# Prompt state recurrence of a Mamba-2 mixer: one fused VectorE instruction per head of 64 columns

### Which function is being tuned?

```python
    st = jnp.einsum('bcsgn,bcsgrp->bcgrpn', Bm, xw).astype(jnp.float32)
    chunk_decay = jnp.exp(a_cs[:, :, -1])

    def step(h, inp):
        d, s = inp
        return d[..., None, None] * h + s, h

    h_last, h_prev = lax.scan(step, h0.astype(jnp.float32),
                              (jnp.moveaxis(chunk_decay, 1, 0), jnp.moveaxis(st, 1, 0)))
    y_off = jnp.einsum('bcqgn,cbgrpn->bcqgrp', Cm, h_prev) * jnp.exp(a_cs)[..., None]
```

### Which lines change?

For each chunk, the product of the state with the decays (256 columns, one instruction) and the sum with the increment (256 columns, another one) become four instructions, one for each head, of the form (in * scalar) + in, with the head's decay as a column of scalars and the increment read from PSUM. They are issued back to back, and the last raises the semaphore that the next chunk and ScalarE wait for. The wait for TensorE's increments now stands ahead of all of the chunk's work.

```diff
             if c == 3:
                 dve.wait_ge(act_done, ('ST0', u))
-            e.tensor_tensor(dst.rearrange("p (h d) -> p h d", h=4), src.rearrange("p (h d) -> p h d", h=4),
-                            cd[:, 4 * g:4 * g + 4, un.part.c0 + c].unsqueeze(2).to_broadcast([128, 4, 64]), ALU.mult).then_inc(dve_done.up(('Sd', u, c)), 1)
             dve.wait_ge(mm_done, ('dS', u, c // 2 * 2))
-            dve.wait_ge(dve_done, ('Sd', u, c))
-            e.tensor_tensor(dst, dst, k.of(('dS', u, c // 2 * 2))[:, c % 2 * 256:(c % 2 + 1) * 256], ALU.add).then_inc(
-                dve_done.up(('S', u, c), *([('out', ('dS', u, c - 1))] if c % 2 else [])), 1)
+            ds = k.of(('dS', u, c // 2 * 2))
+            for hh in range(4):
+                hs = slice(hh * 64, (hh + 1) * 64)
+                cc = un.part.c0 + c
+                i = e.scalar_tensor_tensor(dst[:, hs], src[:, hs], cd[:, 4 * g + hh, cc:cc + 1], ds[:, c % 2 * 256 + hh * 64:c % 2 * 256 + (hh + 1) * 64], ALU.mult, ALU.add)
+            i.then_inc(dve_done.up(('S', u, c), *([('out', ('dS', u, c - 1))] if c % 2 else [])), 1)
```

### What did one profiled run look like?

How to read it: one execution, slowest core, us unless ns; L and a number is a source line. 1 busy time by engine, 2 the same in 40 slices (tenths; PEclk the granted TensorE clock), 3 DMA queues, 4 the chain that set the end, 5 groups by cost and what they waited for, 6 DMA issues and landing times.

```text
span 2515.0 us, 37391 instructions; the slowest of 8 cores (2508.8 to 2515.0 us)
## 1 busy us (share of the span) xinstructions
PE 2268.6 (90%) x13042; PEld 1116.6 (44%) x13042; DVE 1158.2 (46%) x1972; ACT 975.6 (39%) x1715; POOL 604.8 (24%) x563
## 2 busy tenths in 40 slices
PE   6999899998799999979999888888876699999996
PEld 2444444444244444434554444444443355455453
DVE  2121577777522421254221478888885322422136
ACT  2110578786211211153110467666762211311124
POOL 2000265554110000000000257666651110000000
PEclk9999899999899999999999999999988799999998
DMA  9656224434684756478456326555454862563432
GB/s 170 85 69 92 56 28 50 42 36 59 119 97 52 98 71 80 64 159 181 63 68 82 100 52 124 116 118 124 105 113 109 161 78 41 78 90 51 69 42 76
DMA packets 242085, 217.99 MB, mean 87 GB/s; under 512 B 50320, under 2 KB 212592, under 8 KB 241776
## 3 DMA queue, kind: packets, MB, share of 16 engines
q0 software_dynamic: 202640, 131.39, 43.1%
q1 hardware_dynamic: 39264, 84.22, 10.8%
HBM read 306.81 MB, written 40.15 MB: 138 GB/s over the span
## 4 chain that ended last, share of the span: by engine, by line
PE 74%; DVE 12%; ACT 6%; issue 5%; DMA 2%; SPq 1%; POOL 0%; DVEq 0%; ACTq 0%; POOLq 0%
PE bank L339 74%; DVE sb_xn L1150 1%; DVE sb_arena L1150 1%; DVE sb_arena L1332 1%; ACT sb_arena L913 1%; ACT sb_arena L877 1%; DMA sb_arena<-xT 1%; DVE sb_arena L1423 1%; DVE sb_arena L1310 1%; DVE sb_arena L1346 1%; DVE sb_arena L1336 1%; DVE sb_arena L1224 1%; DVE sb_arena L1414 1%; DVE sb_arena L1532 1%; ACT sb_arena L839 1%
## 5 line engine op out<-in xcount | busy, mean ns | idle before, releaser
L339 PE MATMUL bank<-sb_xn,sb_wsl 128*128 128x512 bf16 (+1 forms) x4912 | 977.5, 356 | 23.2 <-DVE sb_arena L1346 14.1
L339 PEld LDWEIGHTS bank<-sb_xn,sb_wsl 128*128 128x128 bf16 x4912 | 446.7, 99 | 508.5 <-issue 78.6
L339 PE MATMUL bank<-sb_arena 128*128 128x512 bf16 (+4 forms) x3192 | 480.3, 298 | 34.9 <-DVE sb_arena L1532 7.4
L339 PE MATMUL bank<-sb_arena,sb_wsl 128*128 128x512 bf16 (+1 forms) x2336 | 466.2, 354 | 41.7 <-DVE sb_arena L1423 18.4
L339 PEld LDWEIGHTS bank<-sb_arena 128*128 128x128 bf16 (+1 forms) x3192 | 250.1, 99 | 240.1 <-issue 56.8
L1160 DVE TENSOR_TENSOR sb_arena<-bank,sb_arena 128x512 bf16<-128x512 f32 (+1 forms) x220 | 134.2, 612 | 478.9 <-PE bank L339 477.2
L339 PEld LDWEIGHTS bank<-sb_arena,sb_wsl 128*128 128x128 bf16 x2336 | 214.4, 100 | 274.0 <-issue 60.2
L780 ACT ACTIVATE sb_arena<-bank 128x512 f32<-128x512 f32 (+1 forms) x220 | 116.8, 533 | 505.0 <-PE bank L339 473.2
L339 PE MATMUL bank<-sb_xn,sb_arena 128*128 128x512 bf16 (+1 forms) x1488 | 290.7, 348 | 2.1 <-DVE sb_xn L1150 2.0
L759 ACT ACTIVATE sb_arena<-sb_arena 128x512 bf16<-128x512 f32 (+1 forms) x200 | 100.1, 556 | 316.6 <-DVE sb_arena L1170 259.4
L339 PEld LDWEIGHTS bank<-sb_xn,sb_arena 128*128 128x128 bf16 x1488 | 134.4, 98 | 144.9 <-issue 7.9
(11 more groups left out here) (153 smaller groups left out, 1999.6 us busy)
## 6 DMA issues: line engine op xcount, KB each, us to landing
sb_wsl<-w_gu POOLq DMA_DIRECT2D x25, 1024.0 KB, 17.6
sb_wsl<-w_in POOLq DMA_DIRECT2D x40, 512.0 KB, 11.6
sb_arena<-ssm SPq DMA_DIRECT2D x32, 512.0 KB, 4.5
o_ssm_s<-sb_arena SPq DMA_DIRECT2D x32, 512.0 KB, 2.7
sb_arena<-w_gu POOLq DMA_DIRECT2D x13, 1024.0 KB, 17.1
sb_wsl<-w_d POOLq DMA_DIRECT2D x9, 1024.0 KB, 14.4
sb_wsl<-w_in POOLq DMA_DIRECT2D x32, 256.0 KB, 13.3
hscr<-sb_arena SPq DMA_DIRECT2D x4, 2048.0 KB, 10.6
```

Source lines behind the costliest of these rows:

```text
L339: return e.matmul(out, l, r, start=start, stop=stop)
```

### How long did it take before?

| | before |
|---|---|
| time, median of 2 runs | 2527.6 us (2514.93 to 2540.26) |
| the profiled execution's own time | 2516.56 us |
| its span, slowest core | 2515.0 us (cores 2508.8 to 2515.0) |
| TensorE matmul busy | 2268.6 us, 90% |
| VectorE busy | 1158.2 us, 46%, 1972 instructions |
| ScalarE busy | 975.6 us, 39% |
| GpSimd busy | 604.8 us, 24% |
| the chain that ended last | TensorE 74%, VectorE 12%, ScalarE 6%, issue 5% |

### Did it help?

New time over old: 1.0076, so slower.

The kernel became slower: the ratio of its time to that of the kernel before is 1.0076, with a 95% interval of 1.0046 to 1.0106. The profiled execution took 2530.95 us, against 2516.56 us before, and its slowest core 2529.4 us against 2515.0. (The medians over all executions, 2548.76 us after and 2553.36 us before, hold disturbed ones in differing number; the ratio leaves those out.) The forecast was 2510 us and a gain of about 0.3%.

What follows compares the result with a forecast made beforehand. TensorE paces the first mixer; in the second, VectorE (84.09 busy) and TensorE (82.39) rarely rest. From 2516.6 us, 8 to 9 off in the second and 0 to 2 in the first gave 2507, stated as 2510, range 2496 to 2530.

Steps and rivals of the forecast that it cites:

- The price of the fused instructions: Mixer state units: 0.20 us between starts, 0.27 to the end, a chunk near 0.97 us, a unit 3.9.
- The rival that it named for a loss: Small three-operand instructions don't overlap, 0.33 us each; a unit costs 5.7 us, kernel near 2528; no separate chance given.
- The step that failed: Second mixer: of 16 to 20 us saved on VectorE, 8 to 9 were to reach the kernel's end.
- the lines' share of the chain of waits: Second mixer, 1450 to 1600 us: two lines hold 7.9%, 12 us of 150; a quarter gone is 3 us.
- the saving of all 16 units alike: Second mixer: 1.0 to 1.3 us saved a unit, 16 to 20 us over the stage.
- the first mixer's saving: First mixer, where TensorE sets the pace: about 0.7 us a unit, nobody waits for it; adds 0 to 2 us.

### Why was the prediction wrong?

The forecast was a gain of 7 to 10 us (2507 us, stated as 2510); the kernel became slower by 0.76% (0.46 to 1.06%).

**The price of the fused instructions was right.** It was put at 0.20 us between starts, 0.27 us for one, 3.9 us a unit of four chunks. Measured: 0.19, 0.27 to 0.28 and 3.78 us, against 5.25 before. The rival that it named for a loss, that small instructions with three operands don't overlap and take 0.33 us each, didn't occur; that the 2528 us given for it lie near the measured 2531 is chance.

**The step that failed is the one from VectorE's saved time to the end of the kernel.** It took the lines' share of the chain of waits, 7.9%, and let a quarter of it go, as if all else on VectorE kept its length. But in this kernel the length of a VectorE instruction with two SBUF inputs depends on what GpSimd is at. The profile before showed it: the first decay product took 1.26 us beside GpSimd where others took 0.56, and the sample product 1.07 us where the 256-column sum beside it took 0.43. The prediction used the first of them only as a gain, and never asked what VectorE would meet if it came earlier. It also counted the saving of all 16 units alike. Half of them are worked out in steps whose length they don't set: with the fused form in those units alone such a step took 26.62 us at a clock of 0.94 and 29.15 at 0.82, against 26.62 and 29.17 before, and most of the 1.1 us saved on the states became a longer wait of VectorE for TensorE (2.85 us in place of 1.98).

**The main cause.** In each step of the second mixer that has sample output on VectorE, a sum and a product of 256 columns, both with all inputs in SBUF, follow one another with 0.1 us between. In the kernel before, the sum started 0.23 us ahead of a GpSimd instruction. In the changed kernel it starts 0.42 us behind it; it waits, and GpSimd's next instruction, the build of the diagonal conv weights, 3.79 us long, gets in ahead of the product. The product then stands for 3.65 us in place of 1.07, in six steps. What turned the order is that GpSimd's start moved by the full 1.47 us that the states saved, while VectorE lost 0.65 of them on the sample's first conv products, which came beside another GpSimd instruction. What a step with it should cost can be added up from the timeline: 1.47 saved on the states, 0.65 lost on those conv products (1.76 us in place of 1.11), 0.47 on the sum, 2.58 on the product, in all 2.23 us longer; measured, 28.46 us became 30.68. The six steps together grew from 170.8 to 184.4 us, by 13.6, where the whole core grew by 14.0. In the seventh such step, where GpSimd has no weights to build, the product took 0.43 us, and the step was 1.0 us shorter than before. The first step of the stage gained 0.6 us and the last 1.9, and the six in between lost 4.4, of which below.

Five runs carry it. With only the product's operand moved to PSUM, it took 0.42 us inside the same GpSimd instruction, and the changed kernel went from 1.0076 of the time before to 0.9975 (0.9946 to 1.0004); up to 0.65 us a step of that the edit might also give in the kernel before, which wasn't run. With the fused form only in the units whose states share a step with the product, the kernel was as slow as with the whole change, 1.0071; with it only in the other units, which are as many, 0.9999 (0.9978 to 1.0019). With the GpSimd instruction split in four the product was back at 1.07 us and the step at 28.1, while in the kernel before the split was worth nothing (1.0014, 0.9981 to 1.0048).

The Trainium skill, page "SBUF — State Buffer", section "Who interferes with whom", says that a VectorE instruction with two SBUF inputs contends with a GpSimd instruction that reads SBUF, that the shared ports are an exclusive lock and the order of issue decides who waits, and that an instruction with at most one SBUF input stays clear, outside the modes that use both pairs of ports. The traces agree: 3.65 us behind an instruction of 3.79, and 0.42 us with one input in PSUM. The conv products that took 1.76 us in place of 1.11 are tensor_scalar instructions with one tensor input in SBUF; the same section names that operation among those that can enter such a mode, and whether they did is in no row here.

**A second loss, which the forecast also left out, is TensorE's clock.** The steps in between, of equal work, took 25.5 us at a granted clock of 1.00, 26.6 at 0.94, 28.0 at 0.88, 29.2 at 0.82 (all in the kernel before) and 30.0 at 0.77. Six such steps took 169.4 us after, 165.0 before. In the changed kernel TensorE stood for 5.88 us at the end of a step with the product, and its next eight matmuls of 512 columns took 3.62 us, at the 1.2 GHz level; before it stood for 2.29 us there, and the eight shown took 1.89. With the GpSimd instruction split it stood for 3.31 us, the eight took 3.52 us, and the six steps 174.3 us, which is where that run's gain went: it stayed at 1.0053 (1.0020 to 1.0085), not under 1 as I had expected. VectorE's gain there had made one longer wait out of two: before, TensorE stood for 1.78 us in the middle of the step and 2.29 at its end; in that run 0.31 and 3.31. The Trainium skill, page "TensorE: Matmul & The Clock Gate", section "HAM oscillation — how this bites in real kernels", tells of a matmul kernel in which waits between bursts send the array back to half its clock each time. The rows agree for the longer waits: behind 5.88 us the matmuls took 0.45 us each, against 0.24 at the full level, and in the first 6 us of the step that follows the clock was at the lower level in six steps of six, as it was behind 3.31 us. Behind the 2.29 us of the kernel before it was so in three of six.

That the longer wait causes the loss is not shown, and two runs speak against its being the only cause. With the fused form only in the units of the steps in between, TensorE's waits in the steps with the product were those of the kernel before (1.77 and 2.28 us), and still the six steps took 168.8 us, as four of them had a clock of 0.82 or 0.88, where the kernel before had three. And with the product's operand in PSUM four cores of one execution took 167.8 us and four 171.7, with equal steps ahead. Some 4 us in six steps thus hang on where the clock's falls happen to land, and no run here held the clock fixed. When the old arrival time was restored with extra fused instructions the product went back to 1.07 us, but the kernel stayed at 1.0022 (0.9986 to 1.0058), with 169.5 us for those steps.

**That nobody waits for the first mixer's saving was right.** Its marks moved by less than 1 us in all.

### What carries over to other kernels?

Before making VectorE faster beside a busy GpSimd, list the VectorE instructions behind the change that read two SBUF operands (and others whose length varies between equal instances), and see which GpSimd instruction each would meet if it came a microsecond earlier. GpSimd may start earlier too: what counts is the difference between the two. Two things kept the product from standing behind the whole long instruction here: one operand in PSUM, and the GpSimd instruction cut into pieces. Ask for each kind of step who sets its length, before a saving is counted in all of them. And compare stretches of equal work at equal granted clock before a few microseconds are put down to the code.

### What did the runs show of the hardware?

- Fused (in * scalar) + in instructions of 64 fp32 columns with one operand in PSUM follow each other by 0.19 us, 0.85 us for four; they didn't lengthen beside GpSimd (272 to 283 ns in all 512, while the 128 decay products that they replace took from 0.41 to 1.44 us).
- Being 0.42 us late instead of 0.23 us early cost 2.6 us: of two VectorE instructions 0.1 us apart, the first waited for one GpSimd instruction, and the next GpSimd instruction got in ahead of the second, all six times.
- GpSimd gained too: its 61 products of 512 columns in the second mixer, part of which run beside the states, took 1.17 us on the mean before, when the decay products read two SBUF inputs, and 1.04 us after.
- The steps with the product are regular to 0.3 us in the changed kernel (30.7, 30.7, 30.7, 30.7, 31.0, 30.7); the ones between vary from 25 to 30 us with the granted clock.
